# A hybrid attention and Fourier layer on eight cores: the order of the first weight loads, and block 0's Fourier projections moved between its rotary builds

## What was changed

On GpSimd's queue the Fourier columns of w_in go behind `wsh`, `wqb` and `wkv`. The bias is computed and copied in two pieces: columns 512 to 959 at event C, the Fourier columns at a new event U that waits for their load; the scaling of `wp`'s Fourier columns on VectorE moves to U too. Block 0's four Fourier projections leave `first` and stand behind the first two of its four rotary builds, for every engine.

```diff
-    ev += [("C", 0), ("u", 0, 0), ("kr", 0), ("q", 0, 0), ("q", 0, 1), ("u", 0, 1), ("kv", 0), ("u", 0, 2), ("W", 0), ("nq", 0), ("u", 0, 3),
-           ("Nq", 0), ("nk", 0), ("Nk", 0)]
+    ev += [("C", 0), ("kr", 0), ("q", 0, 0), ("q", 0, 1), ("kv", 0), ("W", 0), ("nq", 0), ("Nq", 0), ("nk", 0), ("Nk", 0), ("U", 0)]
     b = queries(0)
-    ev += b[:2] + [("X", 4)] + b[2:4] + [("X", 5), ("R", 2)] + b[4:5] + ...
+    ev += b[:2] + [("u", 0, 0), ("u", 0, 1), ("u", 0, 2), ("u", 0, 3), ("X", 4)] + b[2:4] + [("X", 5), ("R", 2)] + b[4:5] + ...
...
-    first = [("q", 0, 0), ("q", 0, 1), ("kv", 0), ("kr", 0), ("u", 0, 0), ("u", 0, 1), ("u", 0, 2), ("C", 0), ("u", 0, 3)]
+    first = [("q", 0, 0), ("q", 0, 1), ("kv", 0), ("kr", 0), ("C", 0)]
...
-        def bias():
-            for ch in range(8):
+        def bias(chs):
+            for ch in chs:
...
                 e.wait_ge(v_shb, 1)
-                bias()
+                bias(range(4, 8))
...
+            elif kind == "U":                       # TensorE
+                e.wait_ge(l_winu, 16)
+                bias(range(4))
...
+            elif kind == "U":                       # VectorE
                 e.wait_ge(l_winu, 16)
                 for kc in range(8):
                     e.tensor_scalar(out=wp[:, kc, 0:512], in0=win[:, kc, 0:512], scalar1=Acol[:, 0, kc:kc + 1], ...).then_inc(v_wpu, 1)
+                e.wait_ge(p_bias, 2)
+                e.tensor_copy(out=biasc[:, 0:4, :], in_=psum[:, bank["C", 0], 16:24]...).then_inc(v_bias, 1)
+                e.wait_ge(v_bias, 2)
             elif kind == "C":
...
-                e.tensor_copy(out=biasc[:], in_=psum[:, bank[ev], 16:32]...).then_inc(v_bias, 1)
+                e.tensor_copy(out=biasc[:, 4:8, :], in_=psum[:, bank[ev], 24:32]...).then_inc(v_bias, 1)
...
         load_ada(0, wsc, l_sc)
         e.dma_start(out=win[:, :, 512:960], in_=winv[:, :, 512:960]).then_inc(l_win, 16)
-        e.dma_start(out=win[:, :, 0:512], in_=winv[:, :, 0:512]).then_inc(l_winu, 16)
         load_ada(1, wsh, l_sh)
         e.dma_start(out=wqb[:], in_=wqb_d.rearrange("(c p) n -> p c n", p=128)).then_inc(l_wq, 16)
         e.dma_start(out=wkv[:], in_=wkv_d).then_inc(l_wq, 16)
+        e.dma_start(out=win[:, :, 0:512], in_=winv[:, :, 0:512]).then_inc(l_winu, 16)
```

More of the change, by code:

```diff
@@ L93, in front @@
     ev = [("X", 0), ("X", 1), ("R", 0), ("S", 0), ("X", 2), ("X", 3), ("R", 1), ("S", 1)] + [("t", i) for i in range(4)] + [("A", 0)]
-    ev += [("C", 0), ("u", 0, 0), ("kr", 0), ("q", 0, 0), ("q", 0, 1), ("u", 0, 1), ("kv", 0), ("u", 0, 2), ("W", 0), ("nq", 0), ("u", 0, 3),
-           ("Nq", 0), ("nk", 0), ("Nk", 0)]
+    ev += [("C", 0), ("kr", 0), ("q", 0, 0), ("q", 0, 1), ("kv", 0), ("W", 0), ("nq", 0), ("Nq", 0), ("nk", 0), ("Nk", 0), ("U", 0)]
     b = queries(0)
-    ev += b[:2] + [("X", 4)] + b[2:4] + [("X", 5), ("R", 2)] + b[4:5] + [("S", 2), ("X", 6)] + b[5:6] + [("X", 7), ("R", 3)] + b[6:7]
+    ev += b[:2] + [("u", 0, 0), ("u", 0, 1), ("u", 0, 2), ("u", 0, 3), ("X", 4)] + b[2:4] + [("X", 5), ("R", 2)] + b[4:5] + [("S", 2), ("X", 6)] + b[5:6] + [("X", 7), ("R", 3)] + b[6:7]
     ev += [("S", 3), ("t", 4)] + b[7:] + [("t", 5), ("X", 8), ("X", 9), ("R", 4), ("t", 6), ("t", 7)]
@@ L464, in pe @@
                 if i == 5:
-                    e.wait_ge(v_bias, 1)
+                    e.wait_ge(v_bias, 2)
                 for kc in range(8):
@@ L967, in dve @@
                     e.tensor_scalar(out=wp[:, kc, 0:512], in0=win[:, kc, 0:512], scalar1=Acol[:, 0, kc:kc + 1], scalar2=None, op0=ALU.mult).then_inc(v_wpu, 1)
+                e.wait_ge(p_bias, 2)
+                e.tensor_copy(out=biasc[:, 0:4, :], in_=psum[:, bank["C", 0], 16:24].rearrange("p (n r) -> p n r", r=2)).then_inc(v_bias, 1)
+                e.wait_ge(v_bias, 2)
             elif kind == "C":
@@ L972, in dve @@
                 e.wait_ge(p_bias, 1)
-                e.tensor_copy(out=biasc[:], in_=psum[:, bank[ev], 16:32].rearrange("p (n r) -> p n r", r=2)).then_inc(v_bias, 1)
+                e.tensor_copy(out=biasc[:, 4:8, :], in_=psum[:, bank[ev], 24:32].rearrange("p (n r) -> p n r", r=2)).then_inc(v_bias, 1)
                 e.wait_ge(v_bias, 1)
@@ L1297, in pool @@
             elif kind == "nk" and ev[1] == 1:
-                e.wait_ge(p_bias, 1)
+                e.wait_ge(p_bias, 2)
                 e.wait_ge(g_wpc, 8)
```

## What the kernel has to compute

```python
mod = silu(c) @ w_ada + b_ada                  # six chunks of 1024: shift, scale, gate of the mixer, then of the FFN
h_lat = modulate(rms_norm(x, g_pre_mix), sh_m, sc_m)      # h * (1 + scale) + shift
p_lat = h_lat @ w_in                           # (2048, 928): 512 Fourier, 256 q, 128 kv, 32 rotary key columns
u_f, q_a, kv_a, kr_raw = split(p_lat, [512, 768, 896])
# the 256 context tokens: the same, with their own modulation, kv and kr only
kn, v = rms_norm(kv_a, g_kv_a) @ w_kv_b ;  kr = axial_rope(kr_raw)
qn, qr = rms_norm(q_a, g_q_a) @ w_q_b ;    qr = axial_rope(qr)
attn = softmax([qn qr] [kn kr]^T * scale) @ v  # 8 heads, 2048 queries, 2304 keys
four = Re(DFT over positions and group channels of u_f) @ w_fourier
x = x + gate_m * rms_norm([four attn] @ w_out)
x = x + gate_f * rms_norm(swiglu(modulate(rms_norm(x), sh_f, sc_f)))
```

## Baseline

| | before |
|---|---|
| time, median of 3 runs | 985.59 us (983.49 to 1067.58) |
| profiled execution: its own time; span of the slowest core | 981.43 us; 979.9 us |
| busy PE, ACT, DVE, POOL | 91%, 48%, 34%, 19% |
| TensorE from 2.0 to 84.0 us | 36.81 us busy |
| TensorE from 84.4 to 173.0 us | 77.08 us busy |
| loads of x tiles 4 to 7 issued | from 56.64 us |
| chain that ended last: wait for `wsh<-w_ada` | 5% of the span |

### One profiled run, no edit

How to read it: one execution, slowest core, us unless ns; L and a number is a source line. 1 busy time by engine, 2 the same in 40 slices (tenths; PEclk the granted TensorE clock), 3 DMA queues, 4 the chain that set the end, 5 groups by cost and what they waited for, 6 DMA issues and landing times.

```text
span 979.9 us, 18296 instructions; the slowest of 8 cores (974.0 to 979.9 us)
## 1 busy us (share of the span) xinstructions
PE 891.8 (91%) x6519; PEld 447.5 (46%) x6519; DVE 332.8 (34%) x551; ACT 467.9 (48%) x639; POOL 185.6 (19%) x206
## 2 busy tenths in 40 slices
PE   1656888799999999999989999999999999999997
PEld 1323433465555555555534444444444444444443
DVE  1234675755333345444463412221112111111112
ACT  4046664788999999999834411111111111111111
POOL 3222321100000032222333211002232000000332
PEclk9967999999999999999999999999999999999999
DMA  9974914998000642233282999929433355530242
GB/s 174 161 200 140 203 41 62 158 136 199 2 1 2 137 102 60 72 88 87 73 144 87 142 149 132 163 37 162 122 111 104 44 67 70 79 44 1 86 120 96
DMA packets 55062, 99.37 MB, mean 101 GB/s; under 512 B 3376, under 2 KB 32560, under 8 KB 54848
## 3 DMA queue, kind: packets, MB, share of 16 engines
q0 software_dynamic: 37792, 46.47, 33.7%
q1 hardware_dynamic: 17184, 51.73, 18.1%
HBM read 125.58 MB, written 16.78 MB: 145 GB/s over the span
## 4 chain that ended last, share of the span: by engine, by line
PE 82%; DMA 6%; ACT 4%; issue 4%; DVE 2%; POOL 1%; DVEq 0%; ACTq 0%; POOLq 0%; SPq 0%
PE ps L785 16%; PE ps L772 15%; PE ps L767 15%; PE ps L556 13%; PE ps L712 6%; DMA wsh<-w_ada 5%; PE ps L451 5%; PE ps L667 3%; ACT PT L898 3%; PE ps L740 2%; PE ps L601 1%; PE ps L651 1%; PE ps L752 1%; DMA ropet<-rope 1%; PE ps L514 1%
## 5 line engine op out<-in xcount | busy, mean ns | idle before, releaser
L898 ACT ACTIVATE PT<-ps 128x1024 bf16<-128x1024 f32 x288 | 285.7, 1023 | 24.6 <-PE ps L556 14.0
L767 PE MATMUL ps<-h2T,wst 128*128 128x512 bf16 x704 | 166.3, 379 | 1.3 <-ACT sg L915 1.3
L772 PE MATMUL ps<-h2T,wst 128*128 128x512 bf16 x704 | 166.3, 379 | 0.2 <-DVE act L1240 0.2
L556 PE MATMUL ps<-QT,KT 96*128 96x512 bf16 x512 | 153.1, 380 | 8.4 <-ACT PT L898 3.7
L915 ACT ACTIVATE sg<-ps 128x512 f32<-128x512 f32 x88 | 52.5, 597 | 219.9 <-PE ps L767 219.9
L785 PE MATMUL ps<-wd,act 128*128 128x512 bf16 x704 | 152.3, 379 | 2.2 <-DVE act L1240 2.2
L712 PEld LDWEIGHTS ps<-Vt,PT 128*128 128x128 bf16 x2304 | 108.6, 97 | 68.0 <-issue 3.6
L1240 DVE TENSOR_TENSOR act<-sg,ps 128x512 bf16<-128x512 f32 x88 | 60.5, 687 | 219.0 <-PE ps L772 213.4
L712 PE MATMUL ps<-Vt,PT 128*128 128x65 bf16 x2304 | 117.3, 193 | 2.1 <-issue 1.3
L785 PEld LDWEIGHTS ps<-wd,act 128*128 128x128 bf16 x704 | 68.8, 98 | 85.7 <-issue 3.1
L772 PEld LDWEIGHTS ps<-h2T,wst 128*128 128x128 bf16 x704 | 68.8, 98 | 83.6 <-issue 0.7
(11 more groups left out here) (176 smaller groups left out, 744.8 us busy)
## 6 DMA issues: line engine op xcount, KB each, us to landing
wst<-w_gate POOLq DMA_DIRECT2D x10, 1024.0 KB, 13.1
wst<-w_up POOLq DMA_DIRECT2D x10, 1024.0 KB, 18.3
xst<-x SPq DMA_DIRECT2D x16, 512.0 KB, 7.0
wring<-w_ada POOLq DMA_DIRECT2D x4, 2048.0 KB, 20.7
p7x<-x SPq DMA_DIRECT2D x16, 512.0 KB, 5.5
x1s<-p7x SPq DMA_DIRECT2D x16, 512.0 KB, 3.7
p7x<-x1s SPq DMA_DIRECT2D x16, 512.0 KB, 5.0
out<-p7x SPq DMA_DIRECT2D x15, 512.0 KB, 3.6
```

Source lines behind the costliest of these rows:

```text
L556: m = e.matmul(pb(sb + j), lhsT=k_of(h, kt), rhs=QTl[tq][0:96, h, :], start=True, stop=True)
L767: m = e.matmul(pb(6), lhsT=wst[k % 2][0][:, kc, fi * 128:(fi + 1) * 128], rhs=h2T[:, kc, tok:tok + 512], start=kc == 0, stop=kc == 7)
L772: m = e.matmul(pb(7), lhsT=wst[k % 2][1][:, kc, fi * 128:(fi + 1) * 128], rhs=h2T[:, kc, tok:tok + 512], start=kc == 0, stop=kc == 7)
L898: e.activation(out=PT[i % 3][:], in_=pb2((i % 2) * 2), func=AF.Exp).then_inc(a_exp, 1)
```

## Forecast, written ahead of the run

The prediction took the kernel to be bound by its start, TensorE waiting for weights arriving one after another on GpSimd's DMA queue. Late Fourier columns delay tile 4 by 5 us, passed to the end: 984.5 + 5 = 989.5 us, range 981 to 998.

## Measured

New time over old: 1.0046, so close to no change.

| | after |
|---|---|
| time, median of 5 runs | 989.75 us (before, beside it: 984.87 us) |
| ratio to the kernel before | 1.0046, 95% interval 1.0028 to 1.0064 |
| profiled execution: its own time; span of the slowest core | 989.05 us; 987.5 us |
| first scores of attention, mean of the eight cores in the trace | 178.4 us (before: 173.4 us) |

The kernel is slower by about 4.5 us (0.46% of 985). Ratios compare runs in which all eight cores kept the higher granted clock. The page of after shows little of the loss: TensorE is busy for the 891.8 us that it was busy before. In the chain that ended last, the wait for the shift chunk falls from 5% to 4% of the span, and one long wait is new, which the profile can't name; it ends where the Fourier columns land.

What follows compares the result with a forecast made beforehand.

Steps and rivals of the forecast that it cites:

- The gain of the early bias: Block 0's start: the shift chunk lands at about 44.9 us, first evictions go from 56.5 to about 49.
- The landing: Fourier columns of w_in, last on GpSimd's queue: landing between 57 and 68 us beside released loads, taken as 65.
- The upper end: Latest landing of the Fourier columns, 68 us: 3.7 MB at 198 GB/s take 18.6 us.
- The way to the end: Tile 4's square at about 75 us, transposes about 82, 5 us later; the dense stretch passes that to the end.
- The four projections: Block 0's Fourier projections, behind the columns' scaling: 3.6 us each at low clock, faster later, 9 to 11 in all.
- The rival: x loads hardly slow columns, landed by 58; first rotary build at 58, tile 4 transposed 3 us earlier; 981 us.

## Review

### Why the prediction was right

**The main cause.** The change is 0.46% slower because w_in's Fourier columns, now last on GpSimd's queue, share the DMA engines with the x tiles that the weights ahead of them release, and land at 66.3 us in the mean of the cores. TensorE and VectorE meet them ahead of the first rotary build, so this build starts at 67.2, although GpSimd has its weights ready at 60.8: 6.3 us are lost there. (TensorE's idle time at that place is 12.94 us on the slowest core, but the first part of it would have gone to GpSimd's weights anyway.) With nothing changed but that the released x tiles wait until the columns have landed, the columns come at 58.8 us, attention begins at 173.3 in place of 178.4 us, and the kernel takes 0.9983 (0.9971 to 0.9995) of the time before instead of 1.0046. The Trainium skill's page "DMA: Bandwidth & Descriptors", section "Issuing engines are not separate DMA queues", says that transfers run on the same 16 DMA engines and interleave whichever engine started them; the runs agree, with 7.5 us for 2.8 MB of x and table on another queue. Whether it is the engines or the memory behind them that the two queues share, no run tells apart; the mean busy share of the engines was 0.86 to 1.09 in that stretch.

**The parts, added up.** Attention began at 173.4 us before. With the work in the new order but the loads in the old one it begins at 175.5 (+2.1). The new loads with the x tiles held bring it to 173.3 (−2.2), and letting the x tiles go brings it to 178.4 (+5.1). So the early shift chunk gains about what the new place of the projections costs, and contention decides the sign. These are single traces: two of the same kernel, with the tiles held, differ by 1.3 us, which is how far the single terms can be trusted. In the time only the last step is large: the place alone gives a ratio of 1.0008 (0.9991 to 1.0024), not clear of noise.

**The gain of the early bias: right, then lost.** The prediction let the shift chunk land at 44.9 and the first evictions go at about 49; its columns were computed at 46.24, and the first piece of the bias was there at 50.2. The normalized queries were formed from 57.43 us, 8 us earlier than before:

```profile
65.47 1.41 DVE L994 SCALAR_TENSOR_TENSOR qn<-ps,biasc,rbq 128x512 bf16<-128x512 f32 x2 [1.60 <-ACT rbq L834]
```

The first rotary build nevertheless started at 66.93, as before at 67.24. The prediction let it wait for the columns alone and didn't see GpSimd's scaling of the heads' weights, ready at 61.56: some 2 of the 8 us were lost to that, the rest to the columns.

**The landing: right, by two terms that were both low.** For the landing of the Fourier columns the prediction said between 57 and 68 us and took 65. Measured were 66.3 with contention and 57.8 to 58.8 without, so both ends were close. The upper end came from 3.7 MB at 198 GB/s, the rate at which x and a weight chunk had shared the engines earlier. But a fifth x tile, tile 8, goes out behind the four that were counted, and the trace shows 4.13 MB at 264 GB/s from 50.4 us to the landing: more bytes, moved faster. That 65 was so near is in part luck. With 1.0 MB of x beside them in place of 2.8 the columns landed at 62.6 and the ratio was 1.0010 (0.9996 to 1.0024), so the amount counts, and not only the moment at which the other queue starts.

**The way to the end: right.** The prediction put the square of tile 4 at about 75 and its transposes at 82, 5 us later; the slowest core shows 75.60 and 81.70, the mean of the cores 5.8 us later. The dense stretch behind gave almost none of it back: 5.0 us at the start of attention, 4.5 us in the time.

**One term mis-sized.** The four projections were to take 9 to 11 us, starting at the low clock (the granted clock is 0.50, 1.2 GHz, from 56.6 to 70 us). They took 7.75 us, since the clock was at 1.00, 2.4 GHz, from 70 us on. The columns landed 1.0 us later than the 65 of the prediction on that core, so the two errors worked against each other.

**The rival: half right once the loads allowed it.** The prediction gave 981 us, 3.5 us less than before, for the case that the x loads hardly slow the columns. With the x tiles held the median was 982.98 us, a ratio of 0.9983, or about 1.7 us less than before. But tile 4's transposes came only 0.4 us earlier (76.3 for 76.7), not 3, and the first rotary build started at 60.37, not 58: the columns at 58.8 meet GpSimd's scaling of the heads' weights, which held the build until then, and the projections stand ahead of tile 4's square. Attention begins level with the kernel before, so where the 0.17% comes from is not shown.

### What to carry to other kernels

When a load is put behind others, ask what the loads ahead of it release when they land, to the end of that queue's list: what starts then on another queue runs beside the moved load and delays it, here by 7.5 us. Look at each engine's list for the first instruction that needs the late data, since everything behind it waits too; with the same late load waited for behind the rotary builds, which don't need it, attention began 3.3 us earlier (ratio 1.0023, 1.0005 to 1.0040, for 1.0046, 1.0028 to 1.0064). A gate on the released loads, one wait here, can be worth more than the reordering itself: here 0.6%, where the reordering with the gate gained 0.17%.

### What the runs showed of the hardware that was not expected

VectorE's scaling of the Fourier columns, eight instructions, took 2.19 us before and in the changed kernel, but 3.76 and 3.75 us where GpSimd scaled the heads' weights at the same time (with the x tiles held, and with the old order of loads). GpSimd lost little there, 2.48 and 2.50 us for 2.33. In another pairing GpSimd loses: its scaling of two x tiles took 5.53 us beside VectorE's scaling of the Fourier columns, with the projections moved behind the rotary builds, and 3.43 us in the kernel before, while VectorE's took 2.18 us, no more than alone.

```profile
74.60 3.43 POOL L1284 TENSOR_SCALAR xse<-xst,rstd 128x1024 bf16<-128x1024 f32 x2
```

The Trainium skill's page "SBUF — State Buffer", section "SBUF: two separate sides", describes a port pair that the two engines share as an exclusive lock; that in each pairing one engine slows the other agrees with it, and whether one is blocked for a whole instruction these traces don't show.
